# The up slabs of experts 8 to 29 in transfers of four slabs (4 MB) instead of two

### Which function is being tuned?

```python
def hier_moe(h, w_grp, b_grp, w_rt, b_rt, w_up, w_down):
    ...
    def expert_block(args):
        xb, e = args
        gate_up = xb @ w_up[e]          # w_up[e]: 1024 x 1024 float32, 4 MB
        a, u = jnp.split(gate_up, 2, axis=-1)
        return (jax.nn.silu(a) * u) @ w_down[e]   # w_down[e]: 512 x 1024, 2 MB
    ...  # 32 experts, each token goes to two of them, 272 tokens
```

### Which lines change?

For experts 8 to 29 of each expert stage the four up slabs go in one transfer, issued when all four places are free. The other slabs of the stage go as before. In the first expert stage (it begins at ring place 4) the order in which its pairs go through the places is turned from its 48th slab on, which puts each expert's four up slabs side by side. The waits of all readers are counted by transfers; the loops of the path that doesn't run have one more round of eight steps written out.

```diff
@@ -202,16 +202,29 @@
     return plan[i][0] in ("eup", "edown") and plan[i + 1:i + 2] and plan[i + 1][0] in ("eup", "edown") and i % 2 == 0
 
 
+def slabs_at(plan, i):
+
+    for first, size in ((i - i % 4, 4), (i - (i + 2) % 4, 4)):
+        if first >= 0 and plan[first][0] == "eup" and 8 <= plan[first][2] < 30 and plan[first][3:5] == (0, 0) and first <= i < first + 4:
+            return size if i == first else 0
+    if i and paired(plan, i - 1):
+        return 0
+    return 2 if paired(plan, i) else 1
+
+
 def places(plan):
 
-    out, at, n = [], 0, 0
+    out, at, n, start = [], 0, 0, 0
     for i, s in enumerate(plan):
         n = (n + 1 if i and plan[i - 1][0] in ("eup", "edown") else 0) if s[0] in ("eup", "edown") else 0
-        if s[0] in ("eup", "edown") and n // 2 % 6 >= 4:
+        expert = s[0] in ("eup", "edown")
+        if expert and n // 2 % 6 >= 4:
             out.append(RING + 2 * (n // 2 % 6 - 4) + n % 2)
-        else:
-            out.append(at % RING)
-            at += 1
+            continue
+        start = at % RING if expert and n == 0 else start
+        turned = expert and n >= 48 and start == RING - 4
+        out.append((start + (0, 4, 6, 2)[n // 2 % 6] + n % 2) % RING if turned else at % RING)
+        at += 1
     return out
 
 
@@ -228,9 +241,10 @@
 
     count, out = [0] * (RING + 4), []
     for i, p in enumerate(place):
-        second = i and paired(plan, i - 1)
-        count[p - 1 if second else p] += 0 if second else 1
-        out.append((p - 1 if second else p, 16 * count[p - 1 if second else p]))
+        if slabs_at(plan, i):
+            first = p
+            count[first] += 1
+        out.append((first, 16 * count[first]))
     return out
 
 
@@ -589,15 +605,14 @@
                 sp.dma_start(const[:, CONST_EARLY:], ap["const"][:, CONST_EARLY:]).then_inc(s["tables_in"], 16)
 
             def load(i):
-                if before_it[i] is not None:
-                    name, value = free[before_it[i]]
-                    sp.wait_ge(s[name], value)
-                if paired(plan, i):
-                    if before_it[i + 1] is not None:
-                        name, value = free[before_it[i + 1]]
+                n = slabs_at(plan, i)
+                for earlier_one in before_it[i:i + n]:
+                    if earlier_one is not None:
+                        name, value = free[earlier_one]
                         sp.wait_ge(s[name], value)
-                    both = ap["slabs"][i:i + 2].rearrange("n p w -> (n p w)").rearrange("(p w) -> p w", p=P)
-                    sp.dma_start(slab_place(i, 2).rearrange("p n w -> p (n w)"), both).then_inc(slot_loaded[place[i]], 16)
+                if n > 1:
+                    together = ap["slabs"][i:i + n].rearrange("n p w -> (n p w)").rearrange("(p w) -> p w", p=P)
+                    sp.dma_start(slab_place(i, n).rearrange("p n w -> p (n w)"), together).then_inc(slot_loaded[place[i]], 16)
                     return
                 w = slab_width(plan[i])
                 sp.dma_start(slab_place(i)[:, 0, 0:w], ap["slabs"][i, :, 0:w]).then_inc(slot_loaded[place[i]], 16)
@@ -618,7 +633,7 @@
                             sp.wait_ge(s["pe_step"], marks.value("pe_step", (q, "htok", 5)))
                         sp.dma_start(aside[hh].rearrange("p k n -> p (k n)"), ap["aside"][2 * stages[q][1] + hh])\
                             .then_inc(s["aside_in"], 16)
-                elif not (i and paired(plan, i - 1)):
+                elif slabs_at(plan, i):
                     load(i)
                 if i == RING + 1:
                     load_tables()
@@ -1652,11 +1667,11 @@
                 await2("dve", "h")
                 spread_gates(0)
                 up(0)
-                for k in range(8):
+                for k in range(16):
                     step(k)
-                with pe.Fori(0, steps // 8 - 2) as it:
+                with pe.Fori(0, steps // 8 - 3) as it:
                     trip[0] = it
-                    for k in range(8, 16):
+                    for k in range(16, 24):
                         step(k)
                     trip[0] = None
                 for k in range(steps - 8, steps):
...
```

More of the change, by code:

```diff
@@ L457, in host_arrays @@
         v = slab_array(s, a)
-        if paired(plan, i) or (i and paired(plan, i - 1)):
-            slabs[i - i % 2:i - i % 2 + 2].reshape(P, 2, SLAB)[:, i % 2] = v
+        n = slabs_at(plan, i)
+        first, width = (i, n) if n else (first, width)
+        if width > 1:
+            slabs[first:first + width].reshape(P, width, SLAB)[:, i - first] = v
         else:
@@ L2375, in dense_act @@
                 mark2(nc.scalar.copy(view(GTT, T2)[0:NE], ps[0:NE, 7, 0:T2]), "gtt")
-                for k in range(8):
+                for k in range(16):
                     step(k)
-                with act.Fori(0, steps // 8 - 2) as it:
+                with act.Fori(0, steps // 8 - 3) as it:
                     trip[0] = it
-                    for k in range(8, 16):
+                    for k in range(16, 24):
                         step(k)
@@ L3453, in dense_dve @@
                 gated(0)
-                for k in range(8):
+                for k in range(16):
                     step(k)
-                with dve.Fori(0, steps // 8 - 2) as it:
+                with dve.Fori(0, steps // 8 - 3) as it:
                     trip[0] = it
-                    for k in range(8, 16):
+                    for k in range(16, 24):
                         step(k)
```

### What did one profiled run look like?

The page is one execution under the profiler, slowest core; times in us unless marked ns, Lnnn a source line. Parts: engine busy times, 40 slices in busy tenths (PEclk is TensorE's granted clock), DMA queues, the critical chain, the costliest instruction groups (busy, mean ns, idle before and its releaser), DMA issues.

```text
span 2689.5 us, 45217 instructions
## 1 busy us (share of the span) xinstructions
PE 2572.9 (96%) x18906; PEld 1870.0 (70%) x18906; DVE 1369.1 (51%) x2698; ACT 786.5 (29%) x1496; POOL 141.4 (5%) x172
## 2 busy tenths in 40 slices
PE   7999989999999988999999999999999999999998
PEld 7999878999999877999766643333367884333333
DVE  7884664786784554764233414433354631344323
ACT  4341454344332353432243211111133331111110
POOL 0000820000000550000000000000000000000000
PEclk9999989999999998999899999999999999999999
DMA  9877311775776420555221499999982247999998
GB/s 374 311 278 269 147 49 64 265 299 204 291 294 232 173 79 3 219 220 188 79 95 63 188 422 427 428 427 428 428 332 79 109 169 324 427 428 427 427 428 343
DMA packets 72643, 701.54 MB, mean 261 GB/s; under 512 B 8816, under 2 KB 11504, under 8 KB 11760
## 3 DMA queue, kind: packets, MB, share of 16 engines
q1 hardware_dynamic: 72432, 698.54, 64.4%
HBM read 697.46 MB, written 1.05 MB: 260 GB/s over the span
## 4 chain that ended last, share of the span: by engine, by line
PE 83%; DMA 10%; DVE 3%; ACT 2%; issue 1%; SPq 0%; DVEq 0%; ACTq 0%
PE ps L1475 13%; DMA ring<-slabs 10%; PE ps L926 10%; PE ps L1707 9%; PE ps L1708 9%; PE ps L1706 9%; PE ps L1500 6%; PE ps L917 4%; PE ps L1515 4%; PE ps L1270 2%; PE ps L1685 1%; PE ps L908 1%; PE ps L1713 1%; PE ps L893 1%; PE ps L1148 1%
## 5 line engine op out<-in xcount | busy, mean ns | idle before, releaser
L1707 PE MATMUL ps<-arena_parts 128*128 128x256 f32 x2032 | 571.5, 281 | 0.0
L1706 PE MATMUL ps<-arena_parts 128*128 128x256 f32 x2032 | 571.0, 281 | 0.0
L1708 PE MATMUL ps<-arena_parts,ring_parts 128*128 128x256 f32 x2032 | 570.0, 280 | 0.0
L1708 PEld LDWEIGHTS ps<-arena_parts,ring_parts 128*128 128x128 f32 x2032 | 387.9, 191 | 0.0
L1706 PEld LDWEIGHTS ps<-arena_parts 128*128 128x128 f32 x2032 | 382.1, 188 | 0.2
L1707 PEld LDWEIGHTS ps<-arena_parts 128*128 128x128 f32 x2032 | 381.9, 188 | 0.2
L3488 DVE TENSOR_TENSOR ring_parts<-ring,arena_parts 128x2048 fp32r<-128x2048 f32 x140 | 319.2, 2290 | 110.7 <-ACT arena_parts L1901 110.4
L1901 ACT CAST arena_parts<-ring 128x2048 fp32r<-128x2048 f32 x140 | 265.7, 1906 | 296.8 <-DMA ring<-slabs 290.1
L926 PE MATMUL ps<-h,ring 128*128 128x256 f32 (+1 forms) x1152 | 265.9, 387 | 2.0 <-DVE h L3480 1.8
L1475 PE MATMUL ps<-ring,arena 128*64 128x512 f32 x1088 | 248.8, 600 | 19.5 <-DMA ring<-slabs 13.8
L3312 DVE TENSOR_TENSOR x<-ps,x 128x544 f32<-128x544 f32 x256 | 173.5, 719 | 163.0 <-PE ps L1515 110.7
(11 more groups left out here) (434 smaller groups left out, 2984.8 us busy)
## 6 DMA issues: line engine op xcount, KB each, us to landing
ring<-slabs SPq DMA_DIRECT2D x278, 1024.0 KB, 5.3
ring<-slabs SPq DMA_DIRECT2D x128, 2048.0 KB, 16.4
more<-slabs SPq DMA_DIRECT2D x60, 2048.0 KB, 16.3
more<-slabs SPq DMA_DIRECT2D x4, 1024.0 KB, 24.6
arena<-aside SPq DMA_DIRECT2D x2, 1024.0 KB, 13.5
h<-aside SPq DMA_DIRECT2D x2, 1024.0 KB, 7.6
x<-xT SPq DMA_DIRECT2D x1, 1024.0 KB, 5.7
outT<-x SPq DMA_DIRECT2D x4, 256.0 KB, 2.6
```

The costliest lines, as they stand in the source:

```text
L1706: nc.tensor.matmul(out, w_hi, v_hi, start=start, stop=False, skip_group_check=True)
L1707: nc.tensor.matmul(out, w_hi, v_lo, start=False, stop=False, skip_group_check=True)
L1708: return nc.tensor.matmul(out, w_lo, v_hi, start=False, stop=stop, skip_group_check=True)
```

### How fast was the old version?

| what | value |
|---|---|
| time, median of 3 (lowest to highest) | 2692.2 us (2691.43 to 2700.76) |
| profiled execution: its own time / its span | 2691.32 us / 2689.5 us |
| TensorE matmuls busy | 2572.9 us, 96% |
| chain of waits | PE 83%, DMA 10%, VectorE 3% |
| moved by DMA | 701.54 MB, mean 261 GB/s |

### Did it help?

Change in run time: +0.24%.

| | before | after |
|---|---|---|
| time, median of 20 runs each | 2691.44 us (2685.12 to 2700.76) | 2698.48 us (2692.42 to 2702.0) |
| ratio, 95% interval | | 1.0024 (1.0016 to 1.0031) |
| profiled execution: its time / its span | 2691.32 / 2689.5 us | 2700.17 / 2698.4 us |
| TensorE matmuls busy | 2572.9 us | 2581.8 us |
| DMA packets | 72643 | 66308 |

The account below looks back on a forecast made before the run. Transfers were taken to bound both expert stages. TensorE's delay at the stage ends, 2.4 us, plus 4 us of idle DMA engines made about 6 us, shaded down a little, on 2691.44 us: 2697 us predicted, range 2688 to 2706.

Parts of the forecast that it names:

- The stages are bound by transfers: Both expert stages: an expert's six slabs take 14.7 us to transfer, TensorE's work about 13.4 us, so transfers set the pace.
- A queue 12.5 - 4.9 - 2 = 5.6 us deep, hence 4 us of idling: First stage, tenth expert: its transfer is issued about 9.8 us later, the queue covers 5.6 us, engines idle about 4 us.
- Elsewhere the issue that comes about 5 us later just fits: All other transfers of four slabs: the queue just covers an issue 5.1 us later, so nothing is lost.
- No gain in rate: Both expert stages: the engines have no gaps at 427 to 428 GB/s, so fewer, larger transfers bring no higher rate.
- TensorE starts one transfer later on each expert, regains it in the last two experts but for 1.2 us, twice: Both stages: up parts start 4.9 us later, 1.3 and up to 2.39 us are regained, 2.4 us remain together.
- The sum: Whole kernel: 2.4 + 4, about 6 us slower, shaded down a little as the queue may be deeper.
- The way to a faster kernel that was named, a rate higher by 1.5%: Under 4 MB transfers: longer rows save some 10 us of 2 x 325, ending near 2685 us; over 0.5% faster: 4%.

Follow-up runs that it names:

- the second stage alone: Transfers of four slabs in the second expert stage only, no turned places, first stage as in the kernel before: 2694.88 us beside 2693.16, ratio 0.9997 (0.9987 to 1.0007).

### Why was the prediction right, and where a step missed?

The main cause of the slower kernel is one transfer that is issued too late in the first expert stage. Turning the order of the ring places lets two of the four up slabs of the tenth expert take places that a down part has used, so all four are free only 9.8 us after the moment at which the first two used to be issued. The prediction held that the 16 DMA engines, which set the pace, would run dry there once, for about 4 us. They did: those slabs landed 4.8 us later than before. Of that, 4.0 us were left at the end of the stage, and TensorE's own delay at the end made it 5.3 us (395.6 to 400.9 us). It is shown by the wait alone: the old kernel with that one wait added, and nothing larger transferred, has those slabs 4.9 us late, a first stage of 400.6 us and a time 0.11% above before (interval 0.01 to 0.21%). And by its removal: the new kernel with only this expert back in pairs has them 2.0 us late, a first stage of 397.9 us and a ratio of 1.0000 (0.9992 to 1.0009) to before, where the change has 1.0024 (1.0016 to 1.0031).

Point by point:

- *The stages are bound by transfers.* Right. In the kernels whose last experts go in pairs, what the last transfer was late by is what the first stage lost: 1.9, 4.3 and 5.1 us late, 1.9, 4.2 and 5.0 us of stage (turned places with pairs everywhere; last six experts in pairs; the one wait added). Where transfers of four slabs go on up to the thirtieth expert, TensorE's delay comes on top: 4.0 us late and 5.3 us of stage with the change, 0.7 and 2.3 with only the tenth expert in pairs.
- *A queue 12.5 - 4.9 - 2 = 5.6 us deep, hence 4 us of idling.* Right in kind, a little short in size, and two terms were off against each other. The time to landing at the tenth expert was 13.8 us in the kernel before, not 12.5, which was read some 30 us earlier. The fixed time was not 2 us, which the small transfers show (256 KB, 2.6 us to landing): the 4 MB transfer landed 13.7 us after its issue on an empty queue, 3.9 us over its bytes. With both, the depth is 13.8 - 4.9 - 3.9 = 5.0 us and the hole 9.8 - 5.0 = 4.8 us, as measured.
- *Elsewhere the issue that comes about 5 us later just fits.* This step missed: such issues cost 0.1 to 1.9 us where they first came. With the turned places and transfers of two slabs everywhere, so that the tenth expert's pairs are issued only some 5 us later, the first stage still grew by 1.9 us, although the lead there was 13.8 - 4.9 - 2.8 = 6.1 us (2.8 being the fixed time of a 2 MB transfer: 7.7 us to landing on an empty queue). And in the second stage, where nothing is turned, the first transfer of four slabs, issued 5.2 us later than the first of its pairs, landed 1.5 us later than the same slabs before. In the first stage the like transfer lost 0.1 us.
- *No gain in rate.* This missed as well, by little, and to the good side. The transfers of four slabs ran at 429 GB/s over 260 us, beside 428. In the second stage the slabs were 1.4 us late at the tenth expert and 0.4 us at the thirty-first, in the first stage 4.8 and 4.0 us: about 1 us won in each. In the second stage that wins back most of what the first transfer of four slabs lost.
- *TensorE starts one transfer later on each expert, regains it in the last two experts but for 1.2 us, twice.* Right in kind, with the 1.2 us too small: what the stages lost beyond their last landing was 1.3 us in the first and 1.8 us in the second. Two experts in pairs give back 1.3 us each and not 1.3 and 2.39: the 2.39 us was a wait for slabs that came about 1 us late in that one profile, and 4.9 - 2.6 = 2.3 us is near the 2.2 us that TensorE took up the last expert's slabs after their landing. That the second stage grew by just 1.2 us, the number foreseen, is luck: its last transfer landed 0.6 us sooner than in the profile before. With the last six experts in pairs instead of the last two, the wait is back and the stages are 1.1 and 1.7 us shorter.
- *The sum.* 2.4 + 4 us, shaded to 5, gave 2697; the stages lost 5.3 + 1.2 = 6.5 us in the profiles and the medians differ by 7.0 us. So near a number owes something to terms that were off to either side.

The way to a faster kernel that was named, a rate higher by 1.5%, is the small gain above, 429 beside 428 GB/s; what it wins is less than the hole and TensorE's delay take. The Trainium skill, page "DMA: Bandwidth & Descriptors", section "Where 436 GB/s comes from", puts the ceiling of the 16 ports at 435.2 GB/s. The traces agree: 427 to 428 before, and no stretch of 30 us or more above 434 in any run, so that the larger transfers had next to nothing to win.

What stays open: the whole kernel's times can't separate parts of 1 to 2 us. Of those parts (the turn with pairs, TensorE's delay at the end, the second stage alone) only the traces speak, with one profile each, and two profiles of the same stage code differ by up to 0.6 us. The whole times and the stages don't add up everywhere. With the last six experts in pairs, the stages' 4.2 - 0.5 = 3.7 us over before would give a ratio of 1.0014, where 1.0000 (0.9987 to 1.0013) was measured; with only the tenth expert in pairs, their 2.3 + 1.2 = 3.5 us would give 1.0013, where it was 1.0000 (0.9992 to 1.0009). Both intervals end short of that: by the whole times these two kernels win back more than by the profiles, and why is not known. Nor is it shown why transfers that were issued 2.0 to 4.4 us before the one ahead landed came up to 1.7 us late, or why rows of 32 KB run slightly faster.

### What carries over to other kernels?

Where a stage is bound by transfers, a bigger transfer is judged by its waits: it is issued at the latest of the releases of all its places, so compare that delay with the lead of the queue (time to landing, less the transfer's own bytes, less its fixed time, here 3 to 4 us) at that very place and where the lead is thinnest, not at its median, and leave some room: here issues 5 us later, against a lead of 6.1 us by this sum, still cost 1.9 us. Rearranging a ring moves places between readers once, at the seam, and one such late issue can cost more than all the rest of the change. And what a coarser landing delays must be regained before the end: keep enough of the last consumers in small transfers (here the landing in one piece put TensorE 4.9 us back by the sum, each expert in pairs gave 1.3 us of it back, and two were too few).

### What did the runs show of the hardware?

A merged transfer saved 144 packets: 128 of the rows, now of 32 KB each and still one packet per partition, and 16 small ones, as many as there are DMA engines. 44 merges times 144 are 6336, and the packets fell by 6335, those under 512 B by 704 = 44 x 16. Once the transfers of four slabs were under way, the DMA engines' share stayed at 1.00 to 1.01.

On a queue that had just run empty, loads issued by SyncE landed 7.7 us (2 MB) and 13.7 us (4 MB) after their issue, 2.8 and 3.9 us over their bytes at 427 GB/s, with another transfer issued 0.4 us behind each of them. The Trainium skill, page "DMA: Bandwidth & Descriptors", section "Anatomy of one DMA", has about 2.0 us of fixed time, for transfers issued by GpSimd, and puts most of it on the confirmation of the last byte; here the measured 2.8 and 3.9 us decide, and no run shows what they consist of.
